# Attention stage: scores and probabilities in five shared buffers, each operation of an iteration issued a step later, output projections behind the values

## What was changed

- Scores and probabilities share one array `SE` of five buffers, in place of two buffers of scores and three of probabilities; the exponential is taken in place. The sink column is now written in every iteration, not only where i < 2 within a group of four.
- In step s: scores and bias of iteration s as before, exponentials of s-1 (before: s), reciprocal of s-2 (before: s-1), scaling of s-3 (before: s-1), transposes and the copy back of s-4 (before: s-2), values of s-5 (before: s-3), high part of the output of s-6 and low part of s-6 (before: s-4).
- Windows begin one step later, and within a step of the output projection `downs` comes behind `values`. Its 8 units of a window go 1, 3, 2, 2 to the four steps (before 2, 2, 2, 2); the 16 units of the second half go 2, 5, 4, 5 (before 4, 4, 4, 4).
- The norms' steps are put elsewhere (for the first half's norms the sums of squares in steps 43 and 57, not 47 and 55, and in bank 3, not 5), the sample tokens' new scores get a semaphore of their own, and the first block of the next feed-forward network is split over the last steps in another way.

```diff
         PT = place("probs_t", [P, 2, 4, P])
-        EX = place("probs", [P, 3, 2, NBW])
-        SS = place("scores", [P, 2, 2, NBW])
+        SE = place("scores", [P, 5, 2, NBW])
         BI = place("bias", [P, 2, 2, 2 * WIN])
...
 
         ACT_AT = {0: ("sq0",), 1: ("sq1",), 2: ("h0", "h1"), 3: ("root",), 5: ("h2",), 6: ("h3",), 8: ("Sq0",), 9: ("Sq1",),
-                  11: ("Root",), 12: ("hi0",), 14: ("hi1",),
-                  38: ("sq0",), 39: ("sq1",), 41: ("h0", "h1"), 47: ("root",), 50: ("h2",), 51: ("h3",), 52: ("Sq0",), 53: ("Sq1",),
-                  55: ("Root",), 57: ("hi0",), 60: ("hi1",)}
+                  11: ("Root",), 12: ("hi0",), 15: ("hi1",),
+                  39: ("sq0",), 40: ("sq1",), 42: ("h0", "h1"), 43: ("root",), 46: ("h2",), 47: ("h3",), 51: ("Sq0",),
+                  53: ("Sq1",), 57: ("Root",), 58: ("hi0",), 60: ("hi1",)}
         DVE_AT = {1: ("f0",), 2: ("f1",), 4: ("s0", "s1"), 5: ("a0", "s2"), 6: ("a1", "s3"), 7: ("a2",), 8: ("a3",), 9: ("F0",),
-                  10: ("F1",), 12: ("n0a", "n0b"), 13: ("l0a", "l0b"), 14: ("n1a", "n1b"), 15: ("l1a", "l1b"),
-                  39: ("f0",), 40: ("f1",), 48: ("s0",), 49: ("s1",), 50: ("a0", "s2"), 51: ("a1", "s3"), 52: ("a2", "a3"),
-                  53: ("F0",), 54: ("F1",), 56: ("n0a",), 57: ("n0b",), 58: ("l0a", "l0b"), 59: ("n1a",), 60: ("n1b",),
-                  61: ("l1a",), 62: ("l1b",)}
-        PE_AT = {3: "sum", 11: "Sum", 47: "sum", 55: "Sum"}
-        SUM_BANK = {3: 6, 11: 6, 47: 5, 55: 5}
+                  10: ("F1",), 12: ("n0a", "n0b"), 13: ("l0a", "l0b"), 15: ("n1a", "n1b"), 16: ("l1a", "l1b"),
+                  40: ("f0",), 41: ("f1",), 44: ("s0", "s1"), 45: ("a0",), 46: ("a1",), 48: ("s2",), 49: ("s3",),
+                  50: ("a2", "a3"), 52: ("F0",), 54: ("F1",), 58: ("n0a", "n0b"), 59: ("l0a", "l0b"),
+                  60: ("n1a", "n1b"), 61: ("l1a",), 62: ("l1b",)}
+        PE_AT = {3: "sum", 11: "Sum", 43: "sum", 57: "Sum"}
+        SUM_BANK = {3: 6, 11: 6, 43: 3, 57: 3}
 
 
         FIRST_QUERIES = {0: (1, range(0, 3)), 1: (1, range(3, 6)), 2: (1, range(6, 8))} | {3 + y: (2, range(2 * y, 2 * y + 2)) for y in range(4)}
-        QUERY_DONE = {1: 2, 2: 6} | {q: 8 * ((q - 1) // 2) + (1 if q % 2 else 3) for q in range(3, PAIRS)}
+        QUERY_DONE = {1: 2, 2: 6} | {q: 8 * ((q - 1) // 2) + (2 if q % 2 else 4) for q in range(3, PAIRS)}
+
+
+        UNITS = ((0, 1, 4, 6, 8), (0, 2, 7, 11, 16))
+
+        def units_at(k, w):
+            u = UNITS[k // 4]
+            return range(u[w - 4], u[w - 3])
 
         def bias_of(q, e):
 
...
                         if q >= 11 and q % 2 and c == 0:
-                            pe.wait_ge(xsa, 3 * (k - 5) + 3)
-                            if q >= 13:
-                                pe.wait_ge(ms_done, NORMS[3, "post" if q == 13 else "pre", 0])
+                            pe.wait_ge(xsa, 2 * (k - 5) + 2)
                     project(pe, X, BLK["aq", X, p], c, 5 + c if q else 0, q_full, ks)
...
                         m = 2 * e + k
-                        last = nc.tensor.transpose(PS[:, 2, m * P:(m + 1) * P], EX[:, g % 3, e, k * WIN:(k + 1) * WIN],
+                        last = nc.tensor.transpose(PS[:, 2, m * P:(m + 1) * P], SE[:, g % 5, e, k * WIN:(k + 1) * WIN],
                                                    ident[:])
...
                         pe.wait_ge(q_ev, AQ[1, min(2 * k - 4, 7), 1])
+                    if k in (4, 6):
+                        pe.wait_ge(ms_done, NORMS[3, "post" if k == 4 else "pre", 0])
...
             pe.wait_ge(kt_ev, 1)
-            for s in range(NIT + 4):
-                k, w = divmod(s, 8)
+            for s in range(NIT + 5):
+                k, w = divmod(s - 1, 8)
                 d = k - 4
                 if s < NIT:
                     scores(s)
                 if s == 0:
                     pe.wait_ge(dn_add, dn_end((1, FG - 1)))
-                if 2 <= s < NIT + 2:
-                    transposed(s - 2)
-                if k == 0:
-                    if w in FIRST_QUERIES:
-                        query(*FIRST_QUERIES[w])
-                elif w < 2 and k < 8:
+                if 4 <= s < NIT + 4:
+                    transposed(s - 4)
+                if s in FIRST_QUERIES:
+                    query(*FIRST_QUERIES[s])
+                elif w < 2 and 1 <= k < 8:
                     query(2 * k + 1, (FIRST, SECOND)[w])
-                elif w < 4 and k < 7:
+                elif w < 4 and 1 <= k < 7:
                     if k == 3 and w == 2:
                         pe.wait_ge(al_done, 2 * ACTS[2, "mix", 1])
                     query(2 * k + 2, (FIRST, SECOND)[w - 2])
                 if k == 2 and w < 4:
                     keys_values(w // 2, w % 2)
+                if w == 5 and 0 <= d < 4:
+                    s_new(d)
+                if 5 <= s < NIT + 5:
+                    values(s - 5)
                 if w >= 4 and 1 <= k < 8:
-                    units = len(down_units((k - 1) // 4)) // 4
-                    downs(k - 1, range((w - 4) * units, (w - 3) * units))
-                if d >= 0 and w == 4 and d < 4:
-                    s_new(d)
-                if 3 <= s < NIT + 3:
-                    values(s - 3)
-                if s in (20, 22):
-                    by_token((s - 20) // 2)
+                    downs(k - 1, units_at(k - 1, w))
+                if s in (21, 23):
+                    by_token((s - 21) // 2)
                 if d >= 0:
                     if w in (4, 5) and d < 4:
                         s_scores(d, w - 4)
@@ -1807,15 +1813,16 @@
                     if w == 3 and d:
                         s_values(d - 1)
                 if s in PE_AT:
-                    if s >= 47:
-                        pe.wait_ge(xsa, 3 * d + 3)
+                    if SUM_BANK[s] == 3:
+                        pe.wait_ge(dn_add, dn_end(group(k - 2)))
                     pe_step(pe, *pass_at(s), PE_AT[s], SUM_BANK[s])
                 if s == NIT:
                     pe.wait_ge(sa, NIT)
-                elif s == NIT + 2:
+                elif s == NIT + 4:
                     pe.wait_ge(te, NIT)
-                if s >= NIT:
-                    pe_first_block(pe, 2, "u" if w < 2 else "val", (FIRST, SECOND)[w % 2])
+                    pe_first_block(pe, 2, "val", ALL)
+                if NIT <= s < NIT + 4:
+                    pe_first_block(pe, 2, "u", range(2 * (s - NIT), 2 * (s - NIT) + 2))
             downs(7, range(len(down_units(1))))
 
...
             def biased(g):
                 X, q, i, blk, x0 = it_of(g)
-                u, r = g % 2, g % 8
-                if i < 2:
-                    if g >= 2:
-                        dve.wait_ge(es, g - 1)
-                    p = q % 8
-                    nc.vector.tensor_copy(SS[:, u, :, 2 * WIN:NBW], SINK[:, 2 * p:2 * p + 2].unsqueeze(2)).then_inc(sk, 1)
+                u, r, p = g % 5, g % 8, q % 8
+                if g >= 5:
+                    dve.wait_ge(tf, g - 4)
+                else:
+                    dve.wait_ge(sf, g + 1)
+                nc.vector.tensor_copy(SE[:, u, :, 2 * WIN:NBW], SINK[:, 2 * p:2 * p + 2].unsqueeze(2)).then_inc(sk, 1)
                 if i == 0:
                     dve.wait_ge(bi_in[q % 2], 32 * (q // 2) + 32)
                 dve.wait_ge(sf, g + 1)
-                if g >= 2:
-                    dve.wait_ge(es, g - 1)
                 for e in range(2):
-                    last = nc.vector.tensor_tensor_reduce(SS[:, u, e, x0:2 * WIN], PS[:, e, x0:2 * WIN], BI[:, q % 2, e, x0:], -1.0,
+                    last = nc.vector.tensor_tensor_reduce(SE[:, u, e, x0:2 * WIN], PS[:, e, x0:2 * WIN], BI[:, q % 2, e, x0:], -1.0,
                                                           SINK[:, 2 * (q % 8) + e:2 * (q % 8) + e + 1], ALU.add, ALU.min,
                                                           ST[:, r, 2 + e:3 + e])
...
                 last.then_inc(xol, 1)
 
-            for s in range(NIT + 4):
-                k, w = divmod(s, 8)
+            for s in range(NIT + 6):
+                k, w = divmod(s - 1, 8)
                 d = k - 4
-                if 1 <= s <= NIT:
-                    divided(s - 1)
-                if s >= 4 and s % 2 == 1:
-                    lo(s - 4)
+                if s >= 7 and s % 2:
+                    lo(s - 6)
                 if s < NIT:
                     biased(s)
+                if 2 <= s < NIT + 2:
+                    divided(s - 2)
+                if w == 6 and 0 <= d < 4:
+                    s_new(d)
                 for q in range(1, PAIRS):
                     if QUERY_DONE[q] + 1 == s:
                         rest_after(dve, ("aq", q // 8, q % 8))
                 if k == 2 and w in (2, 4):
                     rest_after(dve, ("kv", 1, w // 2 - 1))
-                elif w == 0 and k >= 2:
-                    for t in range(2):
-                        rest_after(dve, ("ao", (k - 2) // 4, (k - 2) % 4, t))
```

(67 more changed lines are left out.)

## What the kernel has to compute

```python
def sink_attend(q, k, v, bias, valid, sinks):
    s = jnp.einsum('bqngd,bknd->bngqk', q, k).astype(jnp.float32) * ATT_HEAD_DIM ** -0.5 + bias
    s = jnp.where(valid, s, -jnp.inf)
    sink = sinks.astype(jnp.float32)[None, :, :, None, None]
    m = jnp.maximum(jnp.max(s, axis=-1, keepdims=True), sink)
    p = jnp.exp(s - m)
    denom = jnp.sum(p, axis=-1, keepdims=True) + jnp.exp(sink - m)
    return jnp.einsum('bngqk,bknd->bqngd', (p / denom).astype(v.dtype), v)
...
    for l in range(DEPTH):
        a = rms_norm(h, p['g_mix_pre'][l])
        ...
            q = (a @ p['w_q_b'][j]).reshape(B, L, ATT_KV_HEADS, ATT_GROUP, ATT_HEAD_DIM)
            ...
            m = o @ p['w_o_b'][j]
        h = h + rms_norm(m, p['g_mix_post'][l])
```

## The kernel as it stood

| | value |
|---|---|
| time, median of 3 (lowest to highest) | 2627.01 us (2624.51 to 2628.49) |
| the profiled execution's own time | 2624.26 us |
| its span | 2622.5 us |
| TensorE matmul busy | 2485.6 us (95%) |
| VectorE busy | 1619.1 us (62%) |
| ScalarE busy | 1147.4 us (44%) |
| mean granted TensorE clock | 0.983 of full speed |

### Its profile

The page is one execution under the profiler, slowest core; times in us unless marked ns, Lnnn a source line. Parts: engine busy times, 40 slices in busy tenths (PEclk is TensorE's granted clock), DMA queues, the critical chain, the costliest instruction groups (busy, mean ns, idle before and its releaser), DMA issues. The chain is left out here.

```text
span 2622.5 us, 37815 instructions
## 1 busy us (share of the span) xinstructions
PE 2485.6 (95%) x15455; PEld 2177.1 (83%) x15455; DVE 1619.1 (62%) x2921; ACT 1147.4 (44%) x1810; POOL 0.2 (0%) x4
## 2 busy tenths in 40 slices
PE   7999999999999999999998899989999999999997
PEld 4777989887788889999997676767788889999996
DVE  5677566576666556666655755665666556655556
ACT  4655454453443333343334766663434334332333
POOL 0000000000000000000000000000000000000000
PEclk9999999999999999999999999999999999999998
DMA  4222223223433333322233332231343333332322
GB/s 156 65 73 73 81 84 106 89 91 103 142 113 105 108 99 105 121 93 86 89 95 99 98 97 67 89 100 52 106 139 97 97 96 96 114 113 81 92 86 96
DMA packets 93433, 255.18 MB, mean 97 GB/s; under 512 B 12499, under 2 KB 43708, under 8 KB 91324
## 3 DMA queue, kind: packets, MB, share of 16 engines
q1 hardware_dynamic: 63884, 202.43, 24.4%
q10 hardware_dynamic: 29376, 50.33, 5.8%
HBM read 225.92 MB, written 26.74 MB: 96 GB/s over the span
## 5 line engine op out<-in xcount | busy, mean ns | idle before, releaser
L438 PE MATMUL banks<-act_hi,w_lo 128*128 128x272 f32 (+1 forms) x2952 | 975.0, 330 | 16.8 <-DVE act_lo L2262 7.5
L438 PE MATMUL banks<-act_hi,w_hi 128*128 128x272 f32 (+1 forms) x2952 | 960.9, 326 | 0.0
L438 PE MATMUL banks<-act_lo,w_hi 128*128 128x272 f32 (+1 forms) x2952 | 959.3, 325 | 0.0
L416 ACT ACTIVATE w_hi<-w_raw 128x1024 fp32r<-128x1024 f32 x366 | 380.7, 1055 | 698.3 <-PE banks L461 490.9
L421 DVE TENSOR_TENSOR w_lo<-w_raw,w_hi 128x1024 fp32r<-128x1024 f32 x366 | 442.6, 1223 | 366.3 <-ACT w_hi L416 366.0
L438 PEld LDWEIGHTS banks<-act_hi,w_lo 128*128 128x128 f32 x2952 | 560.2, 190 | 75.2 <-issue 21.3
L438 PEld LDWEIGHTS banks<-act_lo,w_hi 128*128 128x128 f32 x2952 | 561.1, 190 | 43.0 <-issue 1.7
L438 PEld LDWEIGHTS banks<-act_hi,w_hi 128*128 128x128 f32 x2952 | 559.5, 190 | 43.6
L473 DVE TENSOR_TENSOR acc<-acc,banks 128x272 f32<-128x272 f32 (+1 forms) x624 | 315.0, 520 | 191.7 <-PE banks L461 188.2
L461 PE MATMUL banks<-h_hi,w_lo 128*128 128x272 f32 (+1 forms) x1056 | 348.1, 330 | 30.0 <-DVE acc L473 13.1
L461 PE MATMUL banks<-h_hi,w_hi 128*128 128x272 f32 (+1 forms) x1056 | 345.7, 327 | 0.0
(11 more groups left out here) (231 smaller groups left out, 2591.1 us busy)
## 6 DMA issues: line engine op xcount, KB each, us to landing
w_raw<-wall SPq DMA_DIRECT2D x366, 512.0 KB, 3.6
normed<-h_scratch ACTq DMA_DIRECT2D x20, 352.0 KB, 3.7
h_scratch<-acc ACTq DMA_DIRECT2D x3, 2176.0 KB, 7.6
h_scratch<-acc ACTq DMA_DIRECT2D x3, 2048.0 KB, 8.3
gstates<-state ACTq DMA_DIRECT2D x4, 1024.0 KB, 6.3
gla_s<-gstates ACTq DMA_DIRECT2D x4, 1024.0 KB, 6.6
bias<-bias_scratch ACTq DMA_DIRECT2D x28, 128.0 KB, 2.3
bias_scratch<-bias_rows ACTq DMA_DIRECT2D x8, 383.0 KB
```

The source lines that it names most:

```text
L416: nc.scalar.activation(WH[:, b % RING], WR[:, b % RAW], ACT.Copy).then_inc(w_hi, 1)
L438: last = nc.tensor.matmul(PS[:, bank, 0:n], w, a[X][:, k, o:o + n], start=(k == 0 and first), stop=(k == KT - 1 and w is wh and a is AH))
```

## Expected

TensorE was taken to set the attention stage's time, with its waits to be won. Terms of 11 + 3 + 3 + 3 = 20 us, with nothing counted against them, gave 2607 us, range 2593 to 2623 us.

## On the chip

The edit cost 0.64% of the run time.

The changed kernel takes 2642.11 us (median of 4, 2640.4 to 2644.48) against 2625.76 us for the kernel before in the same series. The ratio is 1.0064 (95% interval 1.0051 to 1.0077): slower by 16 us, where 20 us less was forecast.

The account below looks back on a forecast made before the run.

Parts of the forecast that it names:

- The stage is bound by TensorE, and what can be won are its waits.: Attention stage, 1418 to about 1790 us: TensorE sets the time but isn't kept full; only its waits can change.
- Projections behind the values run in the gap in which the values wait for the low part: 3 us of 7.4 back.: Attention stage: projection matmuls fill the values' 7.4 us wait for the output's low part, 3 us back.
- The transposes' waits for the copy of their result: 11 us of 14.4 back.: Attention stage: ScalarE's copy of transposed probabilities stands behind only earlier steps' data, 11 of 14.4 us back.
- Of 7.7 us of waits for accumulation, 3 us back.: Attention stage: projection matmuls wait less for accumulation as VectorE no longer stops for an exponential, perhaps 3 us.
- With fewer gaps, the clock gives 3 us back.: First two attention stretches, granted clock 0.96 and 0.93, worth 1.8 and 3.2 us: fewer gaps return 3 us.
- 96 more sink copies, 15 us of VectorE, none on the path.: VectorE in attention: 96 more copies of 155 ns, 15 us of busy time, nothing counted on the path.
- The way to a slower time that was named: Attention: late VectorE passes half of 15 us to TensorE, transposes wait as before, 2635 us; slower given 0.07.

## Review

### Why the prediction was wrong

The main cause of the slower time is that the output projection was put behind the values. With that one order undone in the changed kernel, and all else of the change kept, it took 2622.0 us in place of 2642.1 us, and the kernel before took 2623.4 us beside it. The loss needs a second thing besides: the rounded high part of the output is made at the head of ScalarE's next step, behind whatever ScalarE does last in a step. Moved ahead of that, with the projection left behind the values, the changed kernel took 2626.1 us. So each of the two moves alone takes back nearly all of the loss.

Point by point:

- **"The stage is bound by TensorE, and what can be won are its waits."** Right. The loss lies in this stage (408.0 to 426.6 us) and the rest behind it is unchanged (799.3 and 799.5 us).
- **"Projections behind the values run in the gap in which the values wait for the low part: 3 us of 7.4 back."** This is the step that failed, by its sign: this order cost 20 us (2642.1 against 2622.0 us with it undone), of which 15.0 us lie in the stage of the two profiled executions. It was said to fill a gap, and it fills none. In either order one step's projection lies between two sets of values, except at the first projection step of a window, where now none does. (The larger shares of it, 3 and 5 units, also went to steps 14, 22 and so on, whose values are those of an odd iteration, and not to the odd steps.) What the order does change is that a step's last projection unit is followed at once by the next step's scores, transposes and values, so that what VectorE and ScalarE still have to do behind that unit is covered by little more than 1.3 us of scores and transposes. In step 23 the high part is ready at 1542.46 us. The low part comes behind the last unit's accumulation and a norm operation on VectorE, and the values wait for it:

```profile
1544.42 0.69 DVE L472 TENSOR_TENSOR acc<-acc,banks 128x512 f32<-128x512 f32 x1 [0.70 <-PE banks L460]
1545.03 2.49 DVE L582 TENSOR_TENSOR act_lo<-normed,act_hi 128x1088 fp32r<-128x1088 f32 x2
1547.43 0.42 DVE L1864 TENSOR_TENSOR o_lo<-banks,o_hi 128x256 fp32r<-128x256 f32 x1
...
1548.00 0.66 PE L1684 MATMUL banks<-probs_t,v_tok 128*64 128x128 f32 x8 [2.39 <-DVE o_lo L1864]
```

  With the projection ahead of the values again TensorE had two units to do at this place, and the values of step 23 didn't wait. So it went with other waits of the second and third projection steps of a window: with the order undone they are 8.5 us less (2.4 us this one, 2.0 us for ScalarE's copy of the transposed probabilities, 1.8 and 2.4 us for the sample tokens' scores), where the stage's idle time fell by 7.9 us.
- **What the forecast didn't look at: the hand-over from an odd to an even iteration.** Two iterations share a bank, so the values of an even iteration wait until the odd one's output is rounded (ScalarE) and its rest taken (VectorE). These waits went from 7.4 to 24.0 us. Of the 24.0 us, 14.1 are in the first projection step of the seven windows that have one, where before there was no wait for the low part. There only scores and transposes, 1.3 us of work, lie between the two sets of values, as in this row of step 13:

```profile
1477.87 0.69 PE L1684 MATMUL banks<-probs_t,v_tok 128*64 128x128 f32 x4 [3.43 <-DVE o_lo L1864]
```

  In front of the high part ScalarE had a query copy, a weight rounding (1.05 us) and a norm operation (2.01 us). But these 14.1 us don't come from the order: with the projection ahead of the values again it's the projection that waits there, for 14.5 us. By the lists of steps they come with the greater depth. The hand-over is two steps later and the windows are only one, so the last pair of a window, which was rounded a step ahead of the first projection step, is now rounded in it. A further 4.0 us of the 24.0 is a single wait in step 59, where neither kernel has a projection. The change had moved a norm's rounding on ScalarE from step 57 to step 58, right ahead of the high part. The wait stands there with the projection ahead again, too, where before it was short (the kernel before, then the changed one with its projection ahead of the values):

```profile
1762.04 0.66 PE L1678 MATMUL banks<-probs_t,v_tok 128*64 128x128 f32 x8 [0.22 <-DVE o_lo L1859]
```

```profile
1756.81 0.66 PE L1684 MATMUL banks<-probs_t,v_tok 128*64 128x128 f32 x8 [3.98 <-DVE o_lo L1864]
```

  With the high part moved ahead of that rounding the wait was 0.2 us. No run puts the norms' steps back alone, so what they add to the time isn't known.
- **"The transposes' waits for the copy of their result: 11 us of 14.4 back."** The mechanism was right, the size too large. With the narrow form of that copy counted they went from 17.0 to 9.6 us, 7.4 us back. It was no gain for the kernel as a whole: with the projection ahead of the values again, and the deeper pipeline kept, those waits were 10.0 us, yet the time was level with the kernel before (ratio 0.9989, 0.9976 to 1.0001). And where the low part's waits were taken away, those for the copy rose to 17.9 us.
- **"Of 7.7 us of waits for accumulation, 3 us back."** The direction was right and the term too small: between 1418 and 1800 us they all went. The place of the projection isn't the reason, as with the projection ahead of the values again they were gone as well, and in the kernel before, with only the high part made earlier, they were still there (6.3 us in the same stretch). So it was the rest of the change; which part of it, no run shows.
- **"With fewer gaps, the clock gives 3 us back."** Wrong in sign. In the profiled executions the stage's granted clock fell from 0.97 to 0.94, and the matmul time lost to the half level (1.2 of 2.4 GHz) rose from 12.7 to 24.3 us. Idle time rose by only 5.4 us (46.9 to 52.3). So of 18.6 us in the stage, 11.6 are the clock, 5.4 idle time and 1.5 matmul time at full clock. This pair shows more of it than is usual, though. The changed kernel's four executions had a granted clock of 0.978 to 0.980, and the profiled one the lowest; 14 executions of the kernel before had 0.980 to 0.985. As an estimate for the whole kernel, what the clock lacks to 1 times the span is 55 us by the changed kernel's median of 0.979 and 49 us by the other's of 0.9815, so some 7 us more; the same sum gives 14 us for the two profiled executions (0.978 and 0.983). TensorE's waits in the stage are about as many as before (35 against 37), but none was longer than 2.8 us, and four now are (3.2, 3.4, 4.0 and 4.9 us). Each of the four is followed by matmuls at the half level. TensorE around one of them (busy us, granted clock, DMA share, GB/s):

```profile
1760.00:1764.00 4.00, 3.92 (x33) 1.00 0.47 133
1764.00:1768.00 4.00, 0.14 (x2) 0.97 0.00 0
1768.00:1772.00 4.00, 3.88 (x21) 0.50 0.24 68
```

  At 1764 to 1768 us it stands for the low part, and the next 4 us of matmuls run at half clock. The Trainium skill, in "TensorE: Matmul & The Clock Gate", section "HAM oscillation — how this bites in real kernels", describes a loop whose repeated waits send the clock down to its lower level, so that the work behind each wait starts at half speed. The trace agrees: 0.50 behind this wait.
- **"96 more sink copies, 15 us of VectorE, none on the path."** A miscount: 32 copies before and 64 after, so 32 more, 5 us at 0.16 us each. They cost TensorE little: its waits for the biased scores, which VectorE makes right behind these copies, went from 3.1 to 3.6 us.
- **The way to a slower time that was named** (VectorE late through the copies and the regrouped projections, so that the biased scores and the accumulations come late: 2635 us) had the direction right and the place wrong. The waits for the scores were 3.6 us and those for accumulation went away. VectorE was late in another place, with the low part in step 23.

What the runs say for the mechanism. Moving the high part of the output ahead of ScalarE's query copy, rounding and norm work took the changed kernel from 2642.1 to 2626.1 us. In the changed kernel, moving the values ahead of the query projection, with the high part left late, opens the same hand-over in query steps as well: 24 waits for the low part instead of 12, 49.9 us instead of 24.0, and 2678.6 us. ScalarE's move on the kernel before took it from 2623.4 to 2613.9 us, and its waits for the low part fell from 7.4 to 0.5 us. The Trainium skill, in "PSUM — Partial Sum Buffer", section "Engine vs sequencer instructions", has ScalarE's queue as strictly first in, first out. The trace agrees with that for step 13: the output had been ready on TensorE's side since 1473.05 us, and the high part started at 1476.90 us, behind everything listed ahead of it.

Rivals that fell: equal units in the projection steps left the time at 2643.4 us, so thin steps by themselves aren't the cause. All of the change but the order (the depth, the five buffers and the norms' new steps together) shows neither a cost nor a gain while the high part is late (2622.0 against 2623.4 us): its waits for the low part, 21.0 us against 7.4, are made up by shorter ones for the copy (10.0 against 17.0 us) and for accumulation (none against 7.7 us).

What stays open: how the 20 us of the undone order divide. In the stage of that run 7.9 us is idle time, 4.4 us the clock, 2.6 us matmul time at full clock, 15.0 us in all; a further 3.8 us by which the two profiled executions differ lie outside the stage. In the changed kernel, too, the clock's part wasn't the same in every trace: with equal units it was 17.4 us against 24.3 us at more idle time, and the median time was level. (That trace was the fastest of four executions, with a granted clock of 0.982; the others had 0.979, 0.979 and 0.974.) So the split between idle time and clock holds for one execution only. And with the high part early on both sides the changed kernel was 12 us slower than the other (2626.1 against 2613.9 us); the changed kernel with the projection ahead and the high part early, which would divide this into order and depth, was not run.

### What to carry to other kernels

When work is moved to fill one gap, count what lies between a result and its next user in the old order and in the new one: here it was the same amount, and the other engines' work behind the moved part lost its cover. Do the same at the boundary between two kinds of step, where deepening a pipeline can put a hand-over into a step that has nothing to fill it (no wait for the output's low part before, 14.1 us after). An operation that another engine waits for belongs ahead of the long work of its own engine in the same step: one such move of a 0.4 us rounding gave 16 us here and 10 us on the kernel before. More depth, with the rest of the change but without the new order, gave nothing while that rounding was late. Look at waits by their length as well as by their sum, since each of the four longest was followed by half the clock.

### What the runs showed of the hardware

The clock's part was large for so small a change of idle time, and it varied: 5.4 us more idle went with 11.6 us more lost to the half level, with equal units 10.4 us more idle went with 4.7 us more of it (57.3 and 17.4 us against 46.9 and 12.7 us), and in the run with the values ahead of the query projection 24.5 us more idle went with 12.4 us more of it (76.8 and 36.7 us against 52.3 and 24.3 us). Matmul work at full clock isn't quite a constant of the kernel either. For the same 2496 matmuls it was 347.4 us with the projection ahead of the values and 350.0 us behind them. To which kind of matmul the difference belongs depends on how overlapping records are divided, and their ends are modelled. Why it is there, the traces don't tell.
